# Stick-breaking attention: units by pairs of query tiles, values gathered for four units at once, and the sigmoid kept in SBUF for the scan

**Trace summary.** The page is one execution under the profiler, slowest core; times in us unless marked ns, Lnnn a source line. Parts: engine busy times, 40 slices in busy tenths (PEclk is TensorE's granted clock), DMA queues, the critical chain, the costliest instruction groups (busy, mean ns, idle before and its releaser), DMA issues. The chain is left out here.

```text
span 2549.8 us, 46180 instructions
## 1 busy us (share of the span) xinstructions
PE 2434.1 (95%) x15689; PEld 2022.7 (79%) x15691; DVE 1435.7 (56%) x1843; ACT 1186.3 (47%) x2115; POOL 547.7 (21%) x654
## 2 busy tenths in 40 slices
PE   9999999999999999999999999799999999999992
PEld 7888888777777788887888888688877888888881
DVE  5221344598898844444343434758888755565654
ACT  5221211387787611233232321447777645465643
POOL 1000011377777400000000000112222211112112
PEclk9999999999999999999999999899999999999996
DMA  7443322314210143422232322549999766586758
GB/s 264 149 149 116 108 87 112 100 35 171 77 40 17 56 152 103 190 69 91 95 113 90 113 84 85 193 152 386 388 376 367 257 229 204 195 289 204 277 176 306
DMA packets 146481, 424.77 MB, mean 167 GB/s; under 512 B 22602, under 2 KB 31306, under 8 KB 145328
## 3 DMA queue, kind: packets, MB, share of 16 engines
q1 hardware_dynamic: 131952, 387.93, 41.4%
q0 software_dynamic: 14400, 35.05, 5.7%
HBM read 339.65 MB, written 100.66 MB: 173 GB/s over the span
## 5 line engine op out<-in xcount | busy, mean ns | idle before, releaser
L1897 DVE TENSOR_TENSOR moe_w_lo<-moe_w_lo_raw,moe_w_hi (+1 forms) x256 | 298.9, 1221 | 62.7 <-ACT moe_w_hi L1893 56.3
L702 POOL TENSOR_TENSOR stick_weight<-stick_left 128x512 f32<-128x512 f32 (+3 forms) x320 | 288.4, 911 | 85.3 <-DVE stick_left L836 69.5
L1893 ACT CAST moe_w_hi<-moe_w_lo_raw (+1 forms) x256 | 256.1, 1052 | 51.1 <-DMA moe_w_lo_raw<-in_w 27.1
L836 DVE TENSOR_TENSOR_SCAN stick_left<-stick_z_ps,stick_left,stick_any_row 128x512 f32<-128x512 f32 x192 | 236.2, 1271 | 27.1 <-ACT stick_z_ps L797 25.4
L797 ACT ACTIVATE stick_z_ps<-stick_z_ps 128x512 f32<-128x512 f32 (+3 forms) x320 | 168.6, 537 | 61.1 <-PE stick_z_ps L745 44.8
L75 PE MATMUL exp_g_ps<-moe_w_hi,exp_x_hi 128*128 x376 | 151.2, 402 | 10.8 <-DVE exp_x_lo L2427 10.5
L805 ACT COPY stick_weight_t<-stick_t_ps 128x512 f32<-128x512 f32 (+3 forms) x320 | 152.1, 531 | 12.5 <-PE stick_t_ps L763 11.2
L75 PE MATMUL proj_z_ps<-proj_w_hi,proj_h_hi 128*128 128x512 f32 x384 | 151.8, 395 | 2.5 <-DVE proj_h_lo L409 2.5
L2451 DVE TENSOR_TENSOR moe_w_lo<-moe_w_lo_raw,moe_w_hi 128x1024 f32 (+1 forms) x128 | 148.1, 1220 | 8.7 <-ACT moe_w_hi L2407 8.7
L75 PE MATMUL exp_y_ps<-moe_w_hi,exp_h_hi 128*128 128x512 f32 x376 | 150.4, 400 | 2.3 <-DVE exp_h_lo L2447 2.3
L77 PE MATMUL proj_z_ps<-proj_w_hi,proj_h_lo 128*128 128x512 f32 x384 | 150.1, 391 | 0.0
(11 more groups left out here) (317 smaller groups left out, 5643.7 us busy)
## 6 DMA issues: line engine op xcount, KB each, us to landing
moe_w_lo_raw<-in_w SPq DMA_DIRECT2D x384, 512.0 KB, 12.8
proj_w_lo_raw<-in_w_in SPq DMA_DIRECT2D x40, 256.0 KB, 6.3
proj_xs<-in_x SPq DMA_DIRECT2D x16, 512.0 KB, 4.6
qt_scratch<-proj_qk_out SPq DMA_DIRECT2D x16, 512.0 KB, 2.8
kt_scratch<-proj_qk_out SPq DMA_DIRECT2D x16, 512.0 KB, 2.8
mix_q<-qt_scratch SPq DMA_DIRECT2D x16, 512.0 KB, 5.3
mix_out_xs<-in_x SPq DMA_DIRECT2D x16, 512.0 KB, 4.5
x_scratch<-mix_out_xs SPq DMA_DIRECT2D x16, 512.0 KB, 3.0
```

Source lines behind the costliest of these rows:

```text
L702: nc.gpsimd.tensor_tensor(weight[:, n % W_SLOTS, 0:keys], row[:, c * BANK + 1:c * BANK + keys + 1], row[:, c * BANK:c * BANK + keys], ALU. ...
L836: nc.vector.tensor_tensor_scan(row[:, c * BANK:c * BANK + keys][:, ::-1], back, any_row[:, 0:keys], start, ALU.mult, ALU.bypass).then_inc( ...
L1893: nc.scalar.copy(self.w13_hi[:, self.w13_at(e, i)], self.w13_raw[:, self.w13_at(e, i)]).then_inc(self.w13_cut, 1)
L1897: ops.tensor_tensor(self.w13_lo[:, self.w13_at(e, i)], self.w13_raw[:, self.w13_at(e, i)], as_f32(self.w13_hi[:, self.w13_at(e, i)]), ALU. ...
```

**Old kernel.**

| what | value |
|---|---|
| median of three runs | 2552.19 us (2551.84 to 2555.11) |
| profiled execution | 2551.48 us, span 2549.8 us |
| attention stage, by the trace | from 485 to 864 us |
| busy in these 379 us: TensorE (PE) | 362.85 us |
| VectorE (DVE) | 331.27 us |
| ScalarE (ACT) | 303.89 us |
| GpSimd (POOL) | 289.89 us |
| TensorE's granted clock there, share of full speed | 0.99 |
| one scan of 128x512, on average | 1271 ns |

**Task.**

```python
def stick_breaking_attention(q, k, v):
    """q, k, v: (B, S, H, Dh). A[t,s] = beta[t,s] * prod_{s<j<t} (1 - beta[t,j]), s < t."""
    ...
    def block(args):
        i, qi = args
        z = jnp.einsum('bhqd,bhkd->bhqk', qi, kh).astype(jnp.float32) * scale
        q_pos = i * QBLK + jnp.arange(QBLK)
        strict = key_pos[None, :] < q_pos[:, None]
        log_1mb = jnp.where(strict, jax.nn.log_sigmoid(-z), 0.0)
        after = lax.cumsum(log_1mb, axis=3, reverse=True) - log_1mb
        a = jnp.where(strict, jnp.exp(jax.nn.log_sigmoid(z) + after), 0.0)
        return jnp.einsum('bhqk,bhkd->bhqd', a.astype(vh.dtype), vh)
```

**Patch.** The units are ordered by pairs of query tiles: for two neighbouring tiles and one chunk of keys the four units (two tiles, two sides) follow each other. The value matmuls are issued once for four units, with 256 moving columns instead of 128; on the diagonal, where the second tile has one block of 128 keys more, that block gets a matmul of its own. The output is copied for two tiles at once. The sigmoid is written to one of three new buffers in SBUF, and the scan reads it there; a score bank is free again when its sigmoid is done. The rings of weights and of transposed weights change from 8 and 6 to 6 and 8.

```diff
--- before.py
+++ after.py
@@ -640,19 +640,21 @@
 
     units = []
     for pair in range(pairs):
-        for i in range(tiles):
-            for c in range(i // per, -1, -1):
-                keys = (i % per + 1) * P if c == i // per else BANK
-                for side in range(2):
-                    units.append((pair, i, c, side, keys, c == i // per, c == 0))
+        for first in range(0, tiles, 2):
+            for c in range(first // per, -1, -1):
+                for i in (first, first + 1):
+                    keys = (i % per + 1) * P if c == i // per else BANK
+                    for side in range(2):
+                        units.append((pair, i, c, side, keys, c == i // per, c == 0))
     n_units = len(units)
     per_pair = n_units // pairs
     last_of = {(pair, i, c): n for n, (pair, i, c, side, _, _, _) in enumerate(units)}
     end_of = {(pair * tiles + i, side): n for n, (pair, i, c, side, _, _, end) in enumerate(units) if end}
-    SLOTS, W_SLOTS, T_SLOTS, LEFTS = 4, 8, 6, 4
+    SLOTS, W_SLOTS, T_SLOTS, LEFTS = 4, 6, 8, 4
+    K_SLOTS = 3
     HALF = P // 2
     halves = [slice(0, HALF), slice(HALF, P)]
-    T_AT, AV_AT, OUT_AT = 4, 6, 7
+    T_AT, AV_AT, OUT_AT = 4, 8, 9
 
     with ExitStack() as stack:
         s = Scope(nc, stack, "stick")
@@ -661,6 +663,7 @@
         any_row = s.sbuf("any_row", [P, BANK])
         left = s.sbuf("left", [P, LEFTS, tokens + 1])
         weight = s.sbuf("weight", [P, W_SLOTS, BANK])
+        kept_share = s.sbuf("kept_share", [P, K_SLOTS, BANK])
         weight_t = s.sbuf("weight_t", [P, T_SLOTS, per, 2, HALF])
         z_ps = s.psum("z_ps", [P, SLOTS, BANK])
         t_ps = s.psum("t_ps", [P, 2, 2, per, HALF])
@@ -675,6 +678,9 @@
 
         def past(n):
             return n // 2 + 1
+
+        def gathered(n):
+            return n // 4 + 1
 
         def turned(half, blocks):
 
@@ -710,7 +716,7 @@
                     loads.load_v(sp, v, 0, c)
                 for pair in range(pairs - 1):
                     if pair:
-                        sp.wait_ge(av_done, past(pair * per_pair - 1))
+                        sp.wait_ge(av_done, gathered(pair * per_pair - 1))
                     if pair == 1:
                         for i in range(2):
                             sp.wait_ge(loads.y_stored[i], 16 * tiles // 2)
@@ -728,7 +734,7 @@
                     sp.wait_ge(z_done, past(last_of[(pair, tiles - 1, 0)]))
                     loads.load_q(sp, qt, pair + 1, chunks - 1)
                     for c in range(chunks - 1, 0, -1):
-                        sp.wait_ge(av_done, past(last_of[(pair, tiles - 1, c)]))
+                        sp.wait_ge(av_done, gathered(last_of[(pair, tiles - 1, c)]))
                         loads.load_v(sp, v, pair + 1, c)
 
             @block.tensor
@@ -738,7 +744,7 @@
                     if head_of_tile and i % per == 0:
                         pe.wait_ge(loads.k_loaded[c], 16 * (pair + 1))
                         pe.wait_ge(loads.q_loaded[i // per], 16 * (pair + 1))
-                    wait_past(pe, scanned, n + 2 - SLOTS)
+                    wait_past(pe, leave_done, n + 2 - SLOTS)
                     for q_part, k_part in ((0, 0), (0, 1), (1, 0)):
                         for side in range(2):
                             queries = q_sb[loads.rows(side), i // per, q_part, (i % per) * P:(i % per + 1) * P]
@@ -765,17 +771,25 @@
 
                 def gather_values(n):
                     pair, i, c, _, keys, head_of_tile, end_of_tile = units[n]
-                    wait_copies(pe, n)
+                    wait_copies(pe, n + 2)
+                    at = i // 2 % 2
                     if head_of_tile:
                         if i % per == 0:
                             pe.wait_ge(loads.v_loaded[c], 16 * (pair + 1))
-                        wait_past(pe, o_out, pair * tiles + i - 1)
+                        wait_past(pe, o_out, (pair * tiles + i) // 2 - 1)
                     blocks = keys // P
                     for b in range(blocks):
                         for side in range(2):
                             cut = slice(side * head_dim, (side + 1) * head_dim)
-                            last = nc.tensor.matmul(o_ps[cut, i % 2, 0:P], loads.values(pair, c)[:, b, cut], weight_t[:, (n + side) % T_SLOTS, b],
-                                                    start=head_of_tile and b == 0, stop=end_of_tile and b == blocks - 1)
+                            of = (n + side) % T_SLOTS
+                            last = nc.tensor.matmul(o_ps[cut, at, 0:2 * P], loads.values(pair, c)[:, b, cut],
+                                                    weight_t[:, of:of + 3:2, b].rearrange("p i a q -> p i (a q)"),
+                                                    start=head_of_tile and b == 0, stop=end_of_tile and not head_of_tile and b == blocks - 1)
+                    if head_of_tile:
+                        for side in range(2):
+                            cut = slice(side * head_dim, (side + 1) * head_dim)
+                            last = nc.tensor.matmul(o_ps[cut, at, P:2 * P], loads.values(pair, c)[:, blocks, cut],
+                                                    weight_t[:, (n + 2 + side) % T_SLOTS, blocks], start=False, stop=end_of_tile)
                     last.then_inc(av_done, 1)
 
                 for n in range(0, n_units + AV_AT, 2):
@@ -783,7 +797,7 @@
                         scores(n)
                     if 0 <= n - T_AT < n_units:
                         turn_pair(n - T_AT)
-                    if n >= AV_AT:
+                    if n >= AV_AT and n % 4 == 0:
                         gather_values(n - AV_AT)
 
             @block.scalar
@@ -794,12 +808,13 @@
                     keys = units[n][4]
                     z = z_ps[:, n % SLOTS, 0:keys]
                     act.wait_ge(z_done, past(n))
-                    nc.scalar.activation(z, z, ACT.Sigmoid, scale=-1.0).then_inc(leave_done, 1)
+                    wait_past(act, scanned, n + 1 - K_SLOTS)
+                    nc.scalar.activation(kept_share[:, n % K_SLOTS, 0:keys], z, ACT.Sigmoid, scale=-1.0).then_inc(leave_done, 1)
 
                 def copy_turned(n):
                     act.wait_ge(t_done, n // 2 + 1)
                     if n >= T_SLOTS:
-                        act.wait_ge(av_done, past(n - T_SLOTS))
+                        act.wait_ge(av_done, gathered(n - T_SLOTS))
                     blocks = units[n][4] // P
                     for half in range(2):
                         last = nc.scalar.copy(kept(n, half, blocks), turned(half, blocks))
@@ -807,8 +822,8 @@
 
                 def put_out(n):
                     pair, i = units[n][0:2]
-                    act.wait_ge(av_done, past(n))
-                    nc.scalar.copy(yb_t[:, pair, i * P:(i + 1) * P], o_ps[:, i % 2, 0:P]).then_inc(o_out, 1)
+                    act.wait_ge(av_done, gathered(n))
+                    nc.scalar.copy(yb_t[:, pair, i * P:(i + 2) * P], o_ps[:, i // 2 % 2, 0:2 * P]).then_inc(o_out, 1)
 
                 for n in range(n_units + OUT_AT):
                     if n < n_units:
@@ -816,7 +831,7 @@
                     if 0 <= n - T_AT < n_units and n % 2 == 0:
                         copy_turned(n - T_AT)
                     w = n - OUT_AT
-                    if w >= 0 and w % 2 == 1 and units[w][6]:
+                    if w >= 0 and w % 4 == 0 and units[w][6]:
                         put_out(w)
 
             @block.vector
@@ -828,11 +843,11 @@
                     row = left[:, (2 * i + side) % LEFTS]
                     dve.wait_ge(leave_done, n + 1)
                     if not head_of_tile:
-                        dve.wait_ge(scanned, n - 1)
+                        dve.wait_ge(scanned, n - 3)
                     elif pair * tiles + i >= LEFTS // 2:
                         dve.wait_ge(weight_done, end_of[(pair * tiles + i - LEFTS // 2, side)] + 1)
                     start = 1.0 if head_of_tile else row[:, (c + 1) * BANK:(c + 1) * BANK + 1]
-                    back = z_ps[:, n % SLOTS, 0:keys][:, ::-1]
+                    back = kept_share[:, n % K_SLOTS, 0:keys][:, ::-1]
                     nc.vector.tensor_tensor_scan(row[:, c * BANK:c * BANK + keys][:, ::-1], back, any_row[:, 0:keys], start,
                                                  ALU.mult, ALU.bypass).then_inc(scanned, 1)
```

**After the run.** New time over old: 1.0685, so slower.

The changed kernel takes 2726.39 us (2725.0 to 2729.41) beside 2552.02 us before (medians of four runs each): 1.0685 times as long, 95% interval 1.0666 to 1.0703, or 174 us more. All of it lies in the attention stage. Its last output copy begins at 1036.5 us and takes 0.37 us, so the stage ends at 1037 us instead of 864 us, 173 us later; what follows takes 1687 us, as before (1686 us).

What follows compares the result with a forecast made beforehand. VectorE's scans and GpSimd's subtractions in turns were taken to bound the attention stage: 336.8 + 288.4 = 625 us, with overlap 560 to 625 against 379. Of 181 to 246 us more, 225 was taken: 2777 us, range 2690 to 2850.

Steps and rivals of the forecast that it cites:

- the direction: Whole kernel: the change makes it slower, chance 0.84; within 0.2% 0.03, faster 0.13.
- The cause: Attention stage: with both scan inputs in SBUF, scan and GpSimd's subtraction take turns; 181 to 246 us more, 225 taken.
- The sum: Attention stage: scans 336.8 plus subtractions 288.4 make 625 us in turns; with some overlap 560 to 625 us against 379.
- the start-up that still overlaps: Attention stage, scan and subtraction: part of each instruction's start-up can still overlap, 0 to 0.2 us in each of 320 units.
- the joining of two tiles: Attention stage, TensorE: halves the number of value matmuls without fewer columns, worth little; no size in us given.
- The case on the other side: Attention stage: without contention VectorE runs nearly without gaps, stage about 350 us, kernel about 2525 us; chance of faster 0.13.

**Why the direction was right and the parts were sized less well.**

**The cause, forecast and shown.** The prediction was that a scan with both inputs in SBUF takes turns with GpSimd's subtraction, which reads SBUF. That is the main cause of the 174 us. With the sigmoid's move to SBUF alone, in the old order, the kernel took 2711.07 us against 2550.76 us, and the mean subtraction 1578 ns instead of 911 ns. With the whole change, but with the scan's unused second input taken from PSUM (and TensorE waiting for the scan again, as before the change), it took 2568.48 us, and the mean scan of a full chunk fell from 1845 to 1263 ns. With both inputs in SBUF, but GpSimd writing constants instead of subtracting, the scan took 1268 ns. So both conditions are needed: two SBUF inputs on VectorE, and reads on GpSimd. The start value of a scan does not count as such an input: scans read it from SBUF in the kernel before too, and there they overlapped.

The Trainium skill, page "SBUF — State Buffer", section "Who interferes with whom", says that a VectorE instruction with two SBUF inputs contends with a GpSimd instruction that reads SBUF, and not with one that only writes it. The runs agree on both: 1845 ns with the subtraction beside it, 1268 ns with the writes.

**The sum: right in kind, high by some 50 us.** The forecast was 560 to 625 us for the stage, 225 us more than before; it took 552 us, 173 us more. That is below the sum's own lower end; the 2726 us lie in the stated range because it began at 2690 us, lower than the 2733 us to which 560 us lead. The term that was mis-sized is the start-up that still overlaps, an estimate of 0 to 0.2 us a unit that no row stood behind. Rows of the kernel before give it (means by shape):

```profile
L836 DVE TENSOR_TENSOR_SCAN stick_left<-stick_z_ps,stick_any_row 128x512 f32<-128x512 f32 x32 | 37.9, 1208 | 2.6 <-ACT stick_z_ps L797 2.5
L836 DVE TENSOR_TENSOR_SCAN stick_left<-stick_z_ps,stick_any_row 128x128 f32<-128x128 f32 x32 | 12.7, 408 | 6.3 <-ACT stick_z_ps L797 5.6
L702 POOL TENSOR_TENSOR stick_weight<-stick_left 128x512 f32<-128x512 f32 x224 | 232.8, 1039 | 76.9 <-DVE stick_left L836 62.3
L702 POOL TENSOR_TENSOR stick_weight<-stick_left 128x128 f32<-128x128 f32 x32 | 12.0, 397 | 1.9 <-DVE stick_left L836 1.6
```

Over 384 more columns a scan grows by 800 ns and a subtraction by 642 ns, 2.08 and 1.67 ns a column. What is left of the two, 0.14 + 0.18 = 0.32 us a unit, does not depend on the columns. If the parts by column take turns and the fixed parts are hidden, a scan and a subtraction of 512 columns need an estimated 512 x 3.75 = 1.92 us, and of 128 columns 0.48 us. Where the two engines alternated without other waits, the changed kernel took 1.91 us for a scan and a subtraction of 512 columns. With the sigmoid's move alone, two subtractions of 128 columns beside a scan of 128 columns start 0.47 us apart (start us, length us, instruction):

```profile
520.88 1.19 DVE L839 TENSOR_TENSOR_SCAN stick_left<-stick_kept_share,stick_any_row 128x128 f32<-128x128 f32 x1
521.76 0.51 POOL L704 TENSOR_TENSOR stick_weight<-stick_left 128x128 f32<-128x128 f32 x1
522.23 0.40 POOL L704 TENSOR_TENSOR stick_weight<-stick_left 128x128 f32<-128x128 f32 x1
```

So the parts by column take strict turns, as forecast, and the overlap is 0.32 us a unit. Scans of 336.8 us and subtractions of 288.4 us then need 625 - 320 x 0.32 = 523 us in turns; the stage took 539 us with the sigmoid's move alone and 552 us with the whole change. The rest is put down to waits for other engines (after the change the scans idled 49 us, nearly all for the sigmoid) and was not worked out further.

The same page of the Trainium skill, section "SBUF: two separate sides", has whichever instruction starts first hold the shared ports for the whole instruction, while the other fully blocks. The measured 1.91 us agree with that for the parts by column; whole instructions one after the other, 1.27 + 1.04 = 2.31 us, are not what the trace shows.

**The rest of the change: put at little, it cost 18 us.** The sum left out the new order, the joining of two tiles, which was called worth little, and the rings. With these changed, but the sigmoid put back in PSUM and with it TensorE's wait for the scan, the kernel took 2568.93 us against 2550.76 us, 18 us more. The scan waited 57.3 us for the sigmoid instead of 38.0 us, and the transposes' weight loads waited 38.1 us for ScalarE's copies instead of 1.3 us. Which of the three parts it is was not tried. So two errors partly cancelled, and that the time came so close is in part luck: the sigmoid's move was over-sized by 65 us (225 against 160 us), and the 18 us of the rest were left out.

**The case on the other side was drawn too well.** Without contention, the prediction said, the stage was to fall to about 350 us and the kernel to about 2525 us. Where GpSimd only wrote, with TensorE freed of its wait for the scan, the stage took 385.5 us, more than the 379 us of before: the scan's 52.7 us of idle time ahead of it (9.4 + 43.3) were still nearly all for the sigmoid, with TensorE's transposes waiting 35.3 us for copies. The stage with the sigmoid back in PSUM took 394 us, so the cut wait, the sigmoid's new place and GpSimd's shorter work took off 9 us together. The wait that the change cut was not the one that held the scan up most. What the cut wait is worth in the old order, without contention, was not tried.

**The clock is no cause of its own that shows.** TensorE's mean granted clock in the stage was 0.86 of 2.4 GHz after the change and 0.94 with the sigmoid's move alone. These two kernels differ by 2726 - 2711 = 15 us, which the 18 us of the new order, gathering and rings cover already, as far as the two costs add up. Once the second input came from PSUM, the clock was at 0.99.

**What to carry to other kernels.**

Before an operand moves from PSUM to SBUF, count the SBUF inputs of each VectorE instruction, those that its operation ignores too, and see what GpSimd reads in the same stretch: two engines that overlapped can become one queue. Here such a loss showed in the profile as longer instructions on both engines, not as waits between them, so compare the mean time of the same shape before and after. And before a wait is cut, ask what the next one behind it is: here the scan went on waiting for the sigmoid.

**What the runs showed of the hardware.**

An input that the scan's second operation bypasses still counts: moved from SBUF to PSUM, with the data input left in SBUF and TensorE waiting for the scan again, it took the mean full scan from 1845 to 1263 ns and the kernel from 2726 to 2568 us. A start value read from SBUF does not count: these scans of 1263 ns read it there beside their data. Where the data of the scan lie makes no difference that shows by itself: 1263 ns with data in SBUF and the ignored input in PSUM, 1266 ns with data in PSUM and the ones in SBUF. And the two instructions took turns by their columns alone: a scan and a subtraction of 512 columns every 1.91 us, where 2.08 + 1.67 ns a column make 1.92 us, with some 0.3 us of fixed time hidden.
